# Diagonal blocks for the six lowest levels of a within-chunk attention

## The chip, the cores and the metric

The kernel runs on the 8 cores of one Trainium2 chip. Each core has a tensor engine (PE), a vector engine (DVE), a scalar engine (ACT), GpSimd (POOL) and a queue engine (SP) that issues the weight transfers. The metric is the device time of the slowest core in microseconds (us). Three runs of the kernel before gave 681.44, 682.58 and 685.19 us; the median is 682.58.

## The reference, cut to what matters

One decoder layer is computed for 2048 prompt tokens and 8 x 4 sample tokens, in float32. The part that the change touches is the recurrence of the HGRN2 heads, which the reference evaluates chunk by chunk:

```
b = jnp.cumsum(logf, axis=1)
decay = jnp.exp(jnp.where(causal[None, :, :, None, None], b[:, :, None] - b[:, None, :], -jnp.inf))
A = jnp.einsum('bthk,bshk,btshk->bhts', q, k, decay)
o = jnp.einsum('bhts,bshv->bthv', A, v) + jnp.einsum('bthk,bhkv->bthv', q * jnp.exp(b), S)
```

A is a causal score matrix of tokens t against tokens s, with a decay that depends on t, s and the feature k. Around it stand the input projection, a chunk-wise gated MLP, the output projection, an attention over 256 memory tokens and a feed-forward part. The results are y, the recurrent states, the memory keys and values and the normalised v rows.

## The kernel before, in words

Each core owns 256 prompt tokens and 4 sample tokens (260 columns, N) and computes everything for them; it also runs over the 1792 tokens before them to get the recurrent state. Weights come in pairs of 128x512 tiles by SP's queue, are split by ACT and DVE into a high and a low part, and each product is three matmuls (`passes`, line 338). The order of the work on each engine is written out by hand; counters (semaphores) join the engines.

The 256 own tokens are two chunks of 128 (NCH = 2), with 4 heads. The decay is a difference of prefix sums b, so A is built by levels. Level 0 is the diagonal s = t. At level l (1 to 7) the tokens are cut into blocks of w = 2^l; a score belongs to this level if s lies in the first half and t in the second half of the same block. With the prefix sum at the middle of the block as the reference point, both factors of the decay stay below one: DVE forms the arguments (`args`), ACT takes the exponentials (`level_decays`), DVE multiplies by k and q (`decayed`), into one of four buffers lvl.

- `level(l)` on PE (line 510): for each of the two chunks and four heads a 128x128 product of the level's keys and queries, all of it, into bank 4, 5 or 6 of PSUM. Each chunk of a level is a step; a step waits until the one three steps before has been taken out (`att_kept`).
- `keep(l)` on DVE (line 1261): for each chunk one copy under a mask (line 1268), 128 x 512 elements, which moves only the level's own scores from PSUM into att. att has been set to zero by GpSimd (line 304).
- The four sample tokens have 4x4 products of their own (line 555) and small masked copies (line 1315).

Around them on PE stand, in this order: levels 0 and 1 between the quarters of the zu projection, levels 2, 3, the sample levels and level 4, the first half of zg, transposes of the normalised v rows (line 566, which wait for those rows and for the copy of level 4), the third quarter of zg, the mixing matmuls (574 and 576), a cross term (583), the last quarter of zg, levels 5 to 7, transposes of the decayed keys (595) and the output matmuls (607 to 613), which read att and wait for all copies.

On DVE stand around the copies: after level 3's copy the Newton steps (1086 to 1088) and the normalisation of the v rows, then level 4's copy; later the bias of the mixing matmuls (1325), `decayed` of levels 5 to 7, level 5's copy, the scaling of the gate (1217), level 6's copy, the gating product (1343) and level 7's copy. GpSimd multiplies in between two tensors of 128x1040 (lines 311 and 312) and issues the loads of small constants at the start, among them the masks (line 292), and of the memory keys at the end of this part.

The masks and the level matmul in two lines:

```
masks.append((s // w == t // w) & (s % w < w // 2) & (t % w >= w // 2))
m = nc.tensor.matmul(ps[:, 4 + step % 3, h * P:h * P + P], keys[:, h, cols], queries[:, h, cols], start=True, stop=True)
```

## Time and profile before

| | |
|---|---|
| three runs | 681.44, 682.58, 685.19 us |
| span of the profiled execution, slowest core (1) | 675.0 us; the profile gives no other time for this execution |
| spans of the eight cores | 665.1 to 675.0 us |
| PE busy | 633.1 us (94%), weight loads 581.7 us (86%) |
| DVE busy | 390.8 us (58%) |
| ACT busy | 330.2 us (49%) |
| GpSimd busy | 22.7 us (3%) |
| transfers | 94.57 MB, mean 140 GB/s |
| mean granted clock of PE, core 1 | 0.974 of full speed |

The span runs from the first to the last instruction of a core. A matmul of float32 operands is recorded as two passes, each with a weight load and a matmul record; the passes overlap, so their spacing says more than the duration of one. In the granted clock 1.00 is 2.4 GHz and 0.50 is 1.2 GHz. The part of the program described above lies between about 300 and 367 us on core 1.

### The profile page before, as it was taken

The page shows a single profiled execution, that of the slowest core. Times are in us where ns is not written, and L with a number is a line of the kernel's source. Part 1 is how long each engine was busy: PE and PEld are TensorE (multiplying, and loading weights), DVE is VectorE, ACT ScalarE, POOL GpSimd, SP SyncE. Part 2 cuts the span into 40 slices and gives each one's busy share as a digit, 9 for nine tenths or more (in the row PEclk, how much of TensorE's full clock was granted, in tenths as well). Part 3 has the DMA queues.
Part 4 walks back from the last instruction along what each step waited for, and adds up shares of the span by engine and source line. Part 5 has one row for each costly group of instructions (what it writes and reads, how often), then busy time and mean ns, then how long its engine had stood idle before and what let it go on. Part 6 is the DMA issues. An engine that isn't in the chain of part 4 may idle for free.

```text
span 675.0 us, 10119 instructions; the slowest of 8 cores (665.1 to 675.0 us)
## 1 busy us (share of the span) xinstructions
PE 633.1 (94%) x4280; PEld 581.7 (86%) x4280; DVE 390.8 (58%) x509; ACT 330.2 (49%) x443; POOL 22.7 (3%) x37
## 2 busy tenths in 40 slices
PE   3799799999999999999999999799999999999994
PEld 3787677888878879999898989589999999999994
DVE  2684641436455444499987885534967565644456
ACT  3565642654655634684546461432655454433331
POOL 5000000000000000000300000000000000000000
PEclk9899989999999999999989999979999999999998
DMA  8599537322214120134123585024364646566631
GB/s 224 168 272 270 159 124 247 127 63 94 93 64 155 58 67 1 37 120 127 64 64 127 187 276 190 0 95 138 117 215 158 217 156 215 190 188 186 188 96 64
DMA packets 26588, 94.57 MB, mean 140 GB/s; under 512 B 3360, under 2 KB 4400, under 8 KB 25904
## 3 DMA queue, kind: packets, MB, share of 16 engines
q1 hardware_dynamic: 24272, 84.98, 40.1%
q0 software_dynamic: 2272, 8.95, 4.2%
q8 instruction: 34, 0.56, 0.3%
q14 instruction: 10, 0.08, 0.0%
HBM read 90.22 MB, written 3.69 MB: 139 GB/s over the span
## 4 chain that ended last, share of the span: by engine, by line
PE 78%; DVE 9%; DMA 6%; ACT 4%; issue 2%; DVEq 0%; SPq 0%; ACTq 0%
PE ps L338 67%; DMA w_raw<-in_w_all 6%; PE ps L462 2%; PE ps L682 1%; PE ps L524 1%; DVE w_lo L1074 1%; PE ps L654 1%; DVE res_lo L1071 1%; ACT w_hi L754 1%; PE ps L689 1%; DVE yt L1093 1%; PE ps L659 1%; PE ps L445 1%; PE ps L388 0%; PE ps L453 0%
## 5 line engine op out<-in xcount | busy, mean ns | idle before, releaser
L1074 DVE TENSOR_TENSOR w_lo<-w_raw,w_hi 128x1024 fp32r<-128x1024 f32 x104 | 124.7, 1224 | 97.4 <-ACT w_hi L754 97.0
L338 PE MATMUL ps<-a_lo,w_hi 128*128 128x260 f32 (+1 forms) x512 | 149.3, 292 | 16.6 <-DVE w_lo L1074 12.6
L754 ACT CAST w_hi<-w_raw 128x1024 fp32r<-128x1024 f32 x104 | 106.3, 1046 | 104.3 <-PE ps L338 55.0
L338 PE MATMUL ps<-a_hi,w_lo 128*128 128x260 f32 (+1 forms) x512 | 147.5, 288 | 0.0
L338 PE MATMUL ps<-a_hi,w_hi 128*128 128x260 f32 (+1 forms) x512 | 146.9, 287 | 0.0
L338 PEld LDWEIGHTS ps<-a_lo,w_hi 128*128 128x128 f32 x512 | 99.5, 194 | 18.3 <-DVE w_lo L1074 13.0
L338 PEld LDWEIGHTS ps<-a_hi,w_lo 128*128 128x128 f32 x512 | 99.5, 194 | 0.1
L338 PEld LDWEIGHTS ps<-a_hi,w_hi 128*128 128x128 f32 x512 | 99.4, 194 | 0.0
L338 PE MATMUL ps<-res_lo,xh 128*128 128x512 f32 x224 | 89.4, 399 | 1.1 <-DVE res_lo L1071 0.7
L338 PE MATMUL ps<-res_hi,xh 128*128 128x512 f32 x224 | 88.4, 395 | 0.0
L338 PE MATMUL ps<-res_hi,xl 128*128 128x512 f32 x224 | 88.3, 394 | 0.0
L338 PE MATMUL ps<-h_hi,w_hi 128*128 128x260 f32 x256 | 72.3, 282 | 0.0
L338 PE MATMUL ps<-h_lo,w_hi 128*128 128x260 f32 x256 | 72.2, 282 | 0.0
L338 PE MATMUL ps<-h_hi,w_lo 128*128 128x260 f32 x256 | 72.2, 282 | 0.0
L338 PEld LDWEIGHTS ps<-res_lo,xh 128*128 128x128 f32 x224 | 42.2, 188 | 12.3 <-DVE res_lo L1071 2.2
L338 PEld LDWEIGHTS ps<-res_hi,xh 128*128 128x128 f32 x224 | 42.2, 188 | 9.9
L338 PEld LDWEIGHTS ps<-res_hi,xl 128*128 128x128 f32 x224 | 42.2, 188 | 9.5
L338 PEld LDWEIGHTS ps<-h_hi,w_lo 128*128 128x128 f32 x256 | 48.2, 188 | 0.0
L338 PEld LDWEIGHTS ps<-h_lo,w_hi 128*128 128x128 f32 x256 | 48.2, 188 | 0.0
L338 PEld LDWEIGHTS ps<-h_hi,w_hi 128*128 128x128 f32 x256 | 48.2, 188 | 0.0
L338 PE MATMUL ps<-b_lo,w_hi 128*128 128x260 f32 x128 | 37.4, 292 | 1.6 <-DVE w_lo L1074 1.0
L338 PE MATMUL ps<-b_hi,w_lo 128*128 128x260 f32 x128 | 37.0, 289 | 0.0
(278 smaller groups left out, 999.4 us busy)
## 6 DMA issues: line engine op xcount, KB each, us to landing
w_raw<-in_w_all SPq DMA_DIRECT2D x128, 512.0 KB, 4.8
xr<-in_x_pre_t SPq DMA_DIRECT2D x14, 512.0 KB, 4.6
xn<-in_x_pre SPq DMA_DIRECT2D x14, 512.0 KB, 4.9
x<-in_x_own_t SPq DMA_DIRECT2D x1, 1040.0 KB, 7.8
x<-in_mem_t SPq DMA_DIRECT2D x4, 256.0 KB, 12.4
out_mk<-mk_out POOLq DMA_DIRECT2D x2, 512.0 KB, 6.9
out_mv<-x POOLq DMA_DIRECT2D x2, 512.0 KB, 5.2
mk<-out_mk POOLq DMA_DIRECT2D x1, 1024.0 KB, 8.7
```

What stands on the lines that cost most here:

```text
L338: m = nc.tensor.matmul(out, l, r, start=first and i == 0, stop=last and i == 2)
L445: nc.tensor.matmul(ps[:, 5, :], later[:], lf_lo[:, i % 2, :], start=(i == 0), stop=False, skip_group_check=True)
L462: m = nc.tensor.matmul(ps[:, 7, c], kd[:, i % 2, c], vp[:, i % 3, c], start=(i == 0 and h == 0), stop=(i == CH - 1), skip_group_check=True)
L524: m = nc.tensor.matmul(ps[:, 4 + step % 3, h * P:h * P + P], keys[:, h, cols], queries[:, h, cols], start=True, stop=True)
L654: m = nc.tensor.matmul(ps[:, 2 * c + h // 2, (h % 2) * NM:(h % 2) * NM + NM], q8[:, 2 * h + d, c * P:c * P + P], mk[:, 2 * h + d, :], star ...
L659: m = nc.tensor.matmul(ps[0:DS, 4 + h // 2, (h % 2) * NM:(h % 2) * NM + NM], q8[:, 2 * h + d, OWN:N], kt_s[:, 2 * h + d, :], start=(d == 0 ...
L682: m = nc.tensor.matmul(ps[:, i // 2, (i % 2) * OWN:(i % 2) * OWN + OWN], mv[:, t, c], p_t[:, h * MT + t, :], start=(t == 0), stop=(t == MT ...
L689: m = nc.tensor.matmul(ps[:, 7, i * DS:i * DS + DS], v_s[:, t, i * P:i * P + P], p_ts[:, h * MT + t, :], start=(t == 0), stop=(t == MT - 1))
L754: m = nc.scalar.copy(hi, w_raw[:, n % RAW])
L1071: m = nc.vector.scalar_tensor_tensor(lo[:, k, :], raw[:, k, :], g_mix[:, 2 * p + k:2 * p + k + 1], hi[:, k, :].bitcast(F32), ALU.mult, ALU ...
L1074: m = nc.vector.tensor_tensor(lo, raw, hi.bitcast(F32), ALU.subtract)
L1093: nc.vector.tensor_reduce(dst, src.rearrange("p k t -> p t k"), AX.X, ALU.add).then_inc(S(done), 1)
```

## The change: blocks of 32 for levels 0 to 5

Blocks of the levels 0 to 5 are at most 32 tokens wide, so all their scores lie in the four 32x32 blocks on the diagonal of a chunk's 128x128 matrix. The change computes only these. For each chunk, head and block one product with 32 stationary and 32 moving columns is written to the 32 partitions of its block, so that a level of both chunks and all heads fills 128 partitions x 256 elements of one bank. One masked copy of 128x256 takes them into a new tensor att_blocks, for all six levels. A level is one step now; levels 6 and 7 keep their two steps each (10 steps in all, before 16), and every wait is counted anew. GpSimd, once level 5's copy is done, copies att_blocks to the diagonal of att, in four copies of 32 partitions; the copies of levels 6 and 7 wait for this (`att_spread`). The mask table is split in two tables. Seven counters of the feature sums become one.

```diff
-        masks = sb("masks", [P, LEVELS, P])
+        masks = sb("masks", [P, LEVELS - SMALL, P])
+        block_masks = sb("block_masks", [P, SMALL, B])
+        att_blocks = sb("att_blocks", [P, NCH, H, B])
...
@@ gpsimd
             nc.gpsimd.memset(att_s[:], 0.0)
+            nc.gpsimd.memset(att_blocks[:], 0.0)
             nc.gpsimd.memset(att[:], 0.0).then_inc(S("att_zero"), 1)
...
-            pool.wait_ge(S("levels_done"), 2 * LEVELS)
+            pool.wait_ge(S("att_kept"), SMALL)
+            pool.wait_ge(S("att_zero"), 1)
+            for i in range(P // B):
+                rows = slice(i * B, i * B + B)
+                m = nc.gpsimd.tensor_copy(att[rows, 0:NCH, :, rows], att_blocks[rows])
+            m.then_inc(S("att_spread"), 1)
+            pool.wait_ge(S("levels_done"), STEPS)
...
@@ tensor, level(l)
+                keys, queries = (lvl[l % 4],) * 2 if l else (k_t, q_t)
+                if l < SMALL:
+                    if l >= 3:
+
+                        pe.wait_ge(S("att_kept"), l - 2)
+                    for c in range(NCH):
+                        for h in range(H):
+                            for i in range(P // B):
+                                cols = slice(c * P + i * B, c * P + i * B + B)
+                                m = nc.tensor.matmul(ps[i * B:i * B + B, 4 + l % 3, (c * H + h) * B:(c * H + h + 1) * B],
+                                                     keys[:, h, cols], queries[:, h, cols], start=True, stop=True)
+                    m.then_inc(S("levels_done"), 1)
+                    return
...
@@ vector, keep(l)
+                if l < SMALL:
+                    dve.wait_ge(S("levels_done"), l + 1)
+                    if l:
+                        dve.wait_ge(S("att_kept"), l)
+                    blocks = att_blocks[:].rearrange("p c h t -> p (c h) t")
+                    nc.vector.copy_predicated(blocks, block_masks[:, l:l + 1, :].bitcast(I32).to_broadcast([P, NCH * H, B]),
+                                              ps[:, 4 + l % 3, 0:NCH * H * B].rearrange("p (a t) -> p a t", t=B)
+                                              ).then_inc(S("att_kept"), 1)
+                    return
+                dve.wait_ge(S("att_spread"), 1)
```

Two places show what this moves. The first is PE's order from the sum of the second v statistic on, the levels 2 and 3 before (lvl2 and lvl3 are the levels' buffers, ps is PSUM, the last numbers are stationary by moving columns, and x3 is three more of the same):

```order
L388 MATMUL ps<-red1,ones 128x260 [waits ln_sum,vc_ready]
L524 MATMUL ps<-lvl2 128x128 [waits att_kept,lvl_ready,v_tok_ready]
L524 MATMUL ps<-lvl2 128x128 x3
L524 MATMUL ps<-lvl2 128x128 [waits att_kept]
...
L524 MATMUL ps<-lvl3 128x128 [waits att_kept,lvl_ready]
```

and the same place in the changed kernel:

```order
L405 MATMUL ps<-red1,ones 128x260 [waits ln_sum,vc_ready]
L542 MATMUL ps<-lvl2 32x32 [waits lvl_ready,v_tok_ready]
L542 MATMUL ps<-lvl2 32x32 x31
L542 MATMUL ps<-lvl3 32x32 [waits att_kept,lvl_ready]
L542 MATMUL ps<-lvl3 32x32 x31
```

Eight matmuls of 128 columns with a wait in front of each chunk have become 32 of 32 columns with one wait in front. The second place is DVE's order around level 5's copy, before (qe is the scaled query, e_last the decay of a whole chunk, gate the output gate, u the gated MLP's input):

```order
L1335 TENSOR_SCALAR qe<-qe,e_last 128x128 x4
L1268 COPY_PREDICATED att<-masks,ps 128x512 [waits att_kept,levels_done] x2
L1217 TENSOR_TENSOR gate<-ps,rb 128x1040 [waits w_used]
L1268 COPY_PREDICATED att<-masks,ps 128x512 [waits att_kept,levels_done] x2
L1343 TENSOR_TENSOR u<-u,tmp1 128x1040 [waits u_ready,mix_out]
```

and in the changed kernel:

```order
L1371 TENSOR_SCALAR qe<-qe,e_last 128x128 x4
L1295 COPY_PREDICATED att_blocks<-block_masks,ps 128x256 [waits att_kept,levels_done]
L1244 TENSOR_TENSOR gate<-ps,rb 128x1040 [waits w_used]
L1304 COPY_PREDICATED att<-masks,ps 128x512 [waits att_kept,levels_done,att_spread]
L1304 COPY_PREDICATED att<-masks,ps 128x512 [waits att_kept,levels_done]
L1379 TENSOR_TENSOR u<-u,tmp1 128x1040 [waits u_ready,mix_out]
```

Level 5's pair has become one copy of a quarter of the elements, and the first copy of level 6 has a wait for GpSimd that it did not have; only the scaling of the gate stands between the two.

## Rows read from the trace of the kernel before

**Rows 1.** The page: the chain that ended last, shares of the span by line.

```profile
PE ps L338 67%; DMA w_raw<-in_w_all 6%; PE ps L462 2%; PE ps L682 1%; PE ps L524 1%; DVE w_lo L1074 1%; PE ps L654 1%; DVE res_lo L1071 1%; ACT w_hi L754 1%; PE ps L689 1%; DVE yt L1093 1%; PE ps L659 1%; PE ps L445 1%; PE ps L388 0%; PE ps L453 0%
```

**Rows 2.** Timeline, PE, core 1: start us, us, line, out<-in, count [idle before <-releaser].

```profile
323.91 3.73 PE L524 MATMUL ps<-lvl 128*128 128x128 f32 x32
327.57 0.34 PE L555 MATMUL ps<-q_t,k_t 128*4 128x4 f32 x8
327.78 0.54 PE L555 MATMUL ps<-lvl 128*4 128x4 f32 x16
328.25 2.05 PE L524 MATMUL ps<-lvl 128*128 128x128 f32 x16
...
338.11 1.06 PE L566 MATMUL ps<-ident,vv 128*128 128x128 f32 x8 [2.04 <-DVE att L1268]
...
343.87 1.95 PE L574 MATMUL ps<-ws_t,vn_tok 128*128 128x128 f32 x16
...
359.35 0.46 PE L607 MATMUL ps<-att,v_tok 128*128 128x128 f32 x2 [0.56 <-issue]
```

**Rows 3.** Timeline, DVE, core 1, columns as above.

```profile
328.91 1.48 DVE L1086 SCALAR_TENSOR_TENSOR yt<-y 128x260 f32<-128x260 f32 x1
330.42 2.55 DVE L1087 TENSOR_TENSOR yt<-yt,var 128x260 f32<-128x260 f32 x1
...
336.63 1.33 DVE L1268 COPY_PREDICATED att<-masks,ps 128x512 f32<-128x512 int32 x2
...
346.91 1.29 DVE L1325 TENSOR_TENSOR tmp<-ps,bs_row 128x512 f32<-128x512 f32 x2 [2.71 <-PE ps L576]
...
353.18 1.34 DVE L1268 COPY_PREDICATED att<-masks,ps 128x512 f32<-128x512 int32 x2
354.40 1.24 DVE L1217 TENSOR_TENSOR gate<-ps,rb 128x1040 f32<-128x1040 f32 x1
355.54 1.33 DVE L1268 COPY_PREDICATED att<-masks,ps 128x512 f32<-128x512 int32 x2
...
357.90 1.35 DVE L1268 COPY_PREDICATED att<-masks,ps 128x512 f32<-128x512 int32 x2
```

**Rows 4.** Groups by line and shape, DVE: busy us, mean ns | idle before.

```profile
L1268 DVE COPY_PREDICATED att<-masks,ps 128x512 f32<-128x512 int32 x16 | 11.0, 733 | 0.8 <-PE ps L524 0.7
...
L1315 DVE COPY_PREDICATED att_s<-masks,ps 4x16 f32<-4x16 int32 x3 | 0.5, 160 | 0.1
```

**Rows 5.** Timeline, GpSimd, core 1.

```profile
4.06 0.54 POOL L292 DMA_DIRECT2D masks<-in_c_masks  x1
...
283.60 1.37 POOL L304 MEMSET att<- 128x1536 f32 x1
...
327.71 2.40 POOL L311 TENSOR_TENSOR kd_t<-kd_t,k_t 128x1040 f32<-128x1040 f32 x1 [19.48 <-ACT e_last L948]
330.07 2.62 POOL L312 TENSOR_TENSOR qe<-qe,q_t 128x1040 f32<-128x1040 f32 x1
```

**Rows 6.** Windows, PE, core 1: window, length, busy, granted clock, DMA share, GB/s.

```profile
340.00:343.00 3.00, 3.00 (x17) 0.58 0.61 87
...
452.00:455.00 3.00, 2.41 (x11) 0.50 0.00 0
```

**Rows 7.** Timeline, PE, core 4.

```profile
330.93 1.06 PE L566 MATMUL ps<-ident,vv 128*128 128x128 f32 x8 [2.05 <-DVE att L1268]
...
335.14 1.95 PE L574 MATMUL ps<-ws_t,vn_tok 128*128 128x128 f32 x16
```

**Rows 8.** Groups by line and shape, PE, the level matmuls.

```profile
L524 PE MATMUL ps<-lvl 128*128 128x128 f32 x112 | 13.8, 278 | 0.8 <-DVE att L1268 0.8
```

**Rows 9.** Windows, the stretch from 10 to 20 us.

```profile
10.00:20.00 10.00, 7.88 (x39) 0.91 0.99 318
```

**Rows 10.** The chain in order of time: start us, us, what.

```profile
9.95 13.08 DMA w_raw<-in_w_all
```

**Rows 11.** Timeline, PE, core 1, around 450 us.

```profile
449.41 4.67 PE L689 MATMUL ps<-p_ts,v_s 128*128 128x4 f32 x32
```

More of the change, by code:

```diff
@@ L45 @@
 LEVELS = 8
+SMALL = 6
+B = 32
+STEPS = SMALL + 2 * (LEVELS - SMALL)
 CV_BANKS = ((2, 7), (5, 6))
@@ L48 @@
 Y_PIECES = ((0, 3), (3, 6), (6, 8))
-KD_BANKS = (3, 7, 4 + (2 * LEVELS - 3) % 3)
+KD_BANKS = (3, 7, 4 + (STEPS - 3) % 3)
+SUMS = ("mem", "xo", "ln_mean", "ln_var", "x2", "x3", "y")
 EPS = 1e-6
@@ L213, in by_block, with step_of @@
             return t[:, :, 0:n].rearrange("p h (n w) -> p h n w", w=w)
+        def step_of(l, c):
+            return l if l < SMALL else SMALL + 2 * (l - SMALL) + c
         def level_cols(l):
@@ L285, in _ @@
                 for dst, src in ((g_mix[:], I["g_mix"]), (ident[:], I["c_ident"]), (tri[:], I["c_tri"]), (tril[:], I["c_tril"]),
-                                 (masks[:], I["c_masks"]), (lbp_t[:], I["lb_t"]),
+                                 (masks[:], I["c_masks"]), (block_masks[:], I["c_block_masks"]), (lbp_t[:], I["lb_t"]),
                                  (lb_row[:], I["lb_rows"][0:1, :].broadcast_to([P, HW])),
@@ L382, in need, with sum_features @@
                     pe.wait_ge(S("h_lo"), k // 4 + 1)
-            def sum_features(t, bank, n, ready, count, done):
+            def sum_features(t, bank, n, ready, count):
                 pe.wait_ge(S(ready), count)
@@ L515, in level @@
                     pe.wait_ge(S("q_ready"), 1)
+                keys, queries = (lvl[l % 4],) * 2 if l else (k_t, q_t)
[10 more added lines that the diff above has]
+                    return
                 for c in range(NCH):
-                    step = 2 * l + c
-                    if step >= 3:
-                        pe.wait_ge(S("att_kept"), step - 2)
+                    step = step_of(l, c)
+                    pe.wait_ge(S("att_kept"), step - 2)
                     cols = slice(c * P, c * P + P)
                     for h in range(H):
-                        keys, queries = (lvl[l % 4],) * 2 if l else (k_t, q_t)
                         m = nc.tensor.matmul(ps[:, 4 + step % 3, h * P:h * P + P], keys[:, h, cols], queries[:, h, cols],
@@ L562, in _ @@
             pe.wait_ge(S("vn_ready"), 1)
-            pe.wait_ge(S("att_kept"), 10)
+            pe.wait_ge(S("att_kept"), 5)
             for c in range(NCH):
@@ L1261, in keep @@
             def keep(l):
+                if l < SMALL:
[8 more added lines that the diff above has]
+                dve.wait_ge(S("att_spread"), 1)
                 for c in range(NCH):
-                    i = 2 * l + c
+                    i = step_of(l, c)
                     dve.wait_ge(S("levels_done"), i + 1)
-                    if l:
-                        dve.wait_ge(S("att_kept"), i - 1)
-                    nc.vector.copy_predicated(att[:, c], masks[:, l:l + 1, :].bitcast(I32).to_broadcast([P, H, P]),
+                    dve.wait_ge(S("att_kept"), i - 1)
+                    nc.vector.copy_predicated(att[:, c], masks[:, l - SMALL:l - SMALL + 1, :].bitcast(I32).to_broadcast([P, H, P]),
                                               ps[:, 4 + i % 3, :].rearrange("p (h t) -> p h t", t=P)).then_inc(S("att_kept"), 1)
@@ L1314, in _ @@
             for l in range(3):
-                step(nc.vector.copy_predicated(att_s[:], masks[0:DS, l:l + 1, 0:DS].bitcast(I32).to_broadcast([DS, H, DS]),
+                step(nc.vector.copy_predicated(att_s[:], block_masks[0:DS, l:l + 1, 0:DS].bitcast(I32).to_broadcast([DS, H, DS]),
                                                ps[0:DS, 7, l * H * DS:(l + 1) * H * DS].rearrange("p (h t) -> p h t", t=DS)))
@@ L1536 @@
         "ln_v_b": columns(a["ln_v_b"][0]), "b_s": a["b_s"][0].reshape(1, G * P), "w_s_t": a["w_s"][0].transpose(2, 0, 1),
-        "c_ident": s == t, "c_ones": s < P + t, "c_tri": s > t, "c_tril": s <= t, "c_masks": np.stack(masks, 1),
+        "c_ident": s == t, "c_ones": s < P + t, "c_tri": s > t, "c_tril": s <= t, "c_masks": np.stack(masks[SMALL:], 1),
+        "c_block_masks": np.stack([m[s, s // B * B + np.arange(B)[None, :]] for m in masks[:SMALL]], 1),
         "g_final": columns(a["g_final"]),
```

50 lines of the change are left out of this document (25 added, 25 removed).

## The prediction

> **What bounds the kernel now.** I read the page's chain of waits first [rows 1]: line 338, the matmul helper of TensorE (PE), alone carries 67% of the chain that ends last. So what the change does to PE's own time, or to PE's waits, counts in full; work of the other engines counts only where PE waits for it. Next I read PE's timeline around the change [rows 2]. It shows no idle time in brackets from 323.91 until 338.11; there PE has stood 2.04 us, released by DVE's line 1268, the masked copy of level 4. A gap of 0.56 us follows ahead of the output matmuls at 359.35. Then I read DVE's timeline against it [rows 3]: DVE stands 2.71 us for the mixing matmuls, starts at 346.91, and from there works without a gap up to the last masked copy, which ends at 359.25, 0.1 us ahead of the output matmuls. So two places hang on DVE: the copy of level 4, and the whole stretch 346.91 to 359.25. The levels 0 and 1 lie inside PE's unbroken work.
>
> **The masked copies.** Sixteen copies of 128x512 cost 733 ns each, a masked copy of 16 elements 160 ns [rows 4]. The slope is (733 - 160) / 496 = 1.16 ns an element, so one 128x256 copy costs 160 + 240 x 1.16 = 0.44 us, and a low level falls from a pair of 1.33 us to 0.44: 0.89 us off DVE six times. Where does that reach PE?
> - Levels 0 and 1: nowhere, PE does not wait there.
> - Levels 2 and 3: nowhere. After them DVE's Newton steps take 1.48 and 2.55 us [rows 3] and end 0.28 us behind GpSimd's two products, which run from 327.71 to 330.11 and 332.69 [rows 5]. An earlier DVE waits for the same products. Where this cover is missing it would be 0.8 us.
> - Level 4: in full. The transposes leave at 337.2 instead of 338.11: -0.89.
> - Level 5: its pair at 353.18 lies in DVE's closed chain: -0.89, against which stands the new wait.
>
> **The new wait.** The copies of levels 6 and 7 now wait until GpSimd, released by level 5's copy, has spread the blocks in four copies of 32 partitions x 256 elements. Behind the waiting instruction stand on DVE the copies of levels 6 and 7 and the gating product, and PE's last level matmul, the key transposes and the output wait for those. The trace shows no such GpSimd copy. Nearest rows: a memset of 1536 elements takes 1.37 us (0.89 ns an element), a two-input product of 1040 takes 2.40 (2.3 ns) [rows 5]. Four copies one after another then take 4 x (0.1 + 0.23) = 1.3 us or 4 x (0.1 + 0.59) = 2.8; beside one another, since they touch different partitions, as little as one of them, 0.33. Two hand-overs of about 0.15 us each come on top (a copy that ends at 337.96 lets PE start at 338.11). In the meantime DVE scales the gate, 1.14 us to the next start [rows 3]. So DVE waits between 0 and 2.0 us; I take the memset, the row with no second input: 1.3 + 0.3 - 1.15 = 0.45. Level 5 together: -0.89 + 0.45 = -0.44 us, bounds -0.9 to +1.1. GpSimd's key loads wait for the output matmuls anyway, so the spread delays nothing in its own queue.
>
> **The clock.** After the 2.04 us of idle time and the transposes the granted clock of core 1 fell from 2.4 to 1.2 GHz; 340 to 343 shows 0.58 [rows 6]. From the transposes to the mixing matmuls core 1 took 338.11 to 343.87 = 5.76 us [rows 2], core 4, on which it did not fall, 330.93 to 335.14 = 4.21 after 2.05 us of idle time [rows 7]. A fall costs 1.55 us. Since the same idle time gave a fall on one core and none on another, an idle time of 1.2 us makes it less likely and does not exclude it. Bounds 0 and -1.55; I take -0.7.
>
> **The matmuls.** A level of 8 full matmuls is 16 recorded passes; 32 of them start within 323.91 to 327.57, 0.114 us apart, 1.83 us a level [rows 2]. It becomes 32 small matmuls, 64 passes of 32 stationary and 32 moving columns. The nearest row is the sample levels, 4 by 4 columns: 24 passes between 327.57 and 328.25, 0.028 us each [rows 2]. That is also a quarter of 0.114, as a quarter of the columns would give. A level then takes 64 x 0.028 = 1.8 us: nothing won, nothing lost. From above: if loading and streaming do not overlap for small tiles, 2 x 0.0285 = 0.057 a pass and 3.65 us a level; with the cost of a full pass 7.3 us. From below: a floor of 0.025, 0.2 us less a level. I take 0.
>
> The sample levels stand between full matmuls, and the next full pass starts 0.68 us later with no gap behind [rows 2]; I count no price for the change of tile shape. The Trainium skill (TensorEngine Tiling (Array Packing), Key Properties) says that changing the tiling mode drains TensorE. By it a pass ahead of a switch would take its whole 278 ns [rows 8] before the next starts, not 0.114 us; with the four switches of levels 0 and 1 on PE's path the sum would be 0.6 us worse, and the trace shows no such gap.
>
> **The constants.** The mask table shrinks from 512 KB to 128 + 96. Its load is issued at 4.06 us; from 10 to 20 the DMA engines are 0.99 busy at 318 GB/s, and from 9.95 the chain waits 13.08 us for weights [rows 9, 10]. 288 KB less at 318 GB/s is 0.9 us; whether the last piece of the chain comes that much earlier is open: 0 to -0.9, I take -0.4. The added DMA issue, 0.54 us like the one of the masks [rows 5], stands in GpSimd's queue ahead of work that waits for the memory keys; without that cover it costs these 0.54. The seven sum counters that become one rise in the order in which they are awaited, so they cost nothing.
>
> **Sum** against the profiled execution, whose span is 675.0: -0.89 - 0.44 - 0.7 + 0 - 0.4 = -2.4, thus 672.6. The median run, 682.58, is 7.6 us above this span; the page gives no other time for the profiled one, so I carry 7.6 over: **680.2 us**.
>
> **Rivals.**
> - *Slower: small passes do not overlap.* At 0.057 us levels 0 and 1 cost 2 x 1.83 = +3.7 on PE's path. Levels 2 to 4 cost 5.5, of which the idle 2.04 hides as much, and the 0.89 is then lost with it: +3.4. Level 5's copy starts at 354.4, +1.2 - 0.89 + 0.45 = +0.8. With the clock and the constants as above: +6.8, 689.4 us. It turns slower from about 0.040 us a pass, where 128 passes of levels 0 and 1 and the uncovered part of 192 eat the 2.4. Against it: 0.028 for the 4-column passes. For it: those load and stream eight times less.
> - *The clock falls in the small levels.* From 449.41 PE has matmuls of four columns, 4.67 us of them without a gap [rows 11], and yet 452 to 455 is at 0.50 [rows 6]. Should 6 us of quarter-width matmuls (levels 2 to 4) be taken the same way, the next full matmuls cost 1.55 more; 1.15 of it is hidden in the idle time that is left, and the 0.7 is lost: -1.3, 681.3 us.
> - *The spread is the bound,* at the product's rate: +1.1 instead of -0.44: 681.7 us.
> - *All bounds on the good side:* -0.89 - 0.9 - 1.55 - 0.9 - 0.4 = -4.6: 678.0 us.
> - *The four column groups compute at once,* so that four passes take the time of one: a level costs 0.46 us, levels 0 and 1 give 2.7 more: 677.5 us. The 0.028 of passes with almost no columns speaks against it, as a floor for each start. The Trainium skill (TensorEngine Tiling (Array Packing), Theoretical Speedup) promises up to 4 times for such tiles; that is this case.
>
> **How the numbers follow.** Chances: the forecast 0.45, the slower case 0.12, the clock 0.10, the spread 0.10, the good side 0.15, the groups at once 0.05, something else 0.03. About 0.5%, 3.4 us, is what a measurement of this kernel can tell from no change; the three runs before reach from 681.44 to 685.19. Faster by more than that means below 679.2: a quarter of the forecast, most of the good side and the groups, 0.29. Slower, above 686.0: the 0.12. The rest, 0.59, is no change. The forecast's own range is 678.0 to 682.5; down towards the groups and up past clock, spread and the scatter of the runs I take 677.2 to 684.8, which leaves out the slower case.
>
> **What would show it.** In the profile after: masked copies of 128x256 near 0.44 us; 64 level passes in about 1.8 us; the transposes of the normalised values released about 0.9 us nearer to the matmuls before them; the granted clock full behind them; four GpSimd copies of about 0.3 us and a wait on DVE for them of about 0.45; the first weights about 0.4 us earlier. The prediction is wrong if a small pass takes more than 0.04 us, if the spread takes over 2.5 us, or if the clock falls during the small levels.

## The result and the profile after

The changed kernel takes 678.97 us (median of 7 runs, 675.16 to 679.88), the kernel before, in the same rounds, 682.72 us (7 runs, 681.44 to 685.19). The ratio is 0.9922 with a 95% interval of 0.9905 to 0.9940: 5.3 us less, between 4.1 and 6.5. It is faster by more than 0.5%. The forecast of 680.2 us lies 0.3 us above the slowest of these runs, and what it expected to win was 2.4 us. The interval leaves that out; something gave about 3 us that the forecast had at nothing.

To find the place I cut the stretch that the change touches at five marks in PE's timeline: the first pass of level 0, the first transpose of v, the first transpose of the normalised rows vn, the first mixing matmul, the first output matmul. Each length below is the mean over the eight cores of the difference between two first starts, in us.

| kernel | level 0 to v | v to vn | vn to mixing | mixing to output |
|---|---|---|---|---|
| before | 9.34 | 21.68 | 5.20 | 15.47 |
| after | 7.69 | 19.41 | 4.62 | 15.59 |
| difference | -1.65 | -2.27 | -0.58 | +0.12 |
| forecast for it | 0 | -0.89 | -0.7 | -0.44 |

Two of the four are far off, both towards less. The rows say why. First PE's timeline of the changed kernel, core 1, columns as in [rows 2]:

```profile
302.77 0.80 PE L542 MATMUL ps<-q_t,k_t 128*32 128x32 f32 x64
...
306.86 0.76 PE L542 MATMUL ps<-lvl 128*32 128x32 f32 x64
...
318.10 1.33 PE L542 MATMUL ps<-lvl 128*32 128x32 f32 x126
...
319.86 0.74 PE L542 MATMUL ps<-lvl 128*32 128x32 f32 x61
...
324.08 0.39 PE L355 MATMUL ps<-a_hi,w_hi 128*128 128x260 f32 x1 [1.59 <-issue]
...
329.94 1.06 PE L593 MATMUL ps<-ident,vv 128*128 128x128 f32 x8 [1.53 <-DVE att_blocks L1295]
...
334.16 1.95 PE L601 MATMUL ps<-ws_t,vn_tok 128*128 128x128 f32 x16
...
349.52 0.46 PE L634 MATMUL ps<-att,v_tok 128*128 128x128 f32 x2 [0.56 <-issue]
```

A level of 64 small passes is over in 0.76 us, and 0.70 us after its first pass the next matmul starts: 0.011 us a pass, where [rows 2] has 3.73 us for two levels. The prediction took 0.028 a pass, and so no gain. New is a gap of 1.59 us put down to "issue", in the projection that follows levels 2 to 4 (experiment 3). The transposes of vn still wait for the copy of level 4, 1.53 us instead of 2.04.

DVE's and then GpSimd's timeline, same core, against [rows 3, 5]:

```profile
318.91 0.45 DVE L1295 COPY_PREDICATED att_blocks<-block_masks,ps 128x256 f32<-128x256 int32 x1 [0.27 <-PE ps L542]
...
320.73 0.42 DVE L1113 SCALAR_TENSOR_TENSOR yt<-y 128x260 f32<-128x260 f32 x1
321.18 0.43 DVE L1114 TENSOR_TENSOR yt<-yt,var 128x260 f32<-128x260 f32 x1
...
322.11 3.31 DVE L1344 TENSOR_TENSOR vv<-vv,y 128x1040 f32<-128x1040 f32 x1
325.46 3.39 DVE L1346 TENSOR_SCALAR vv<-vv,lng,lnb 128x260 f32<-128x260 f32 x4
...
343.47 0.44 DVE L1295 COPY_PREDICATED att_blocks<-block_masks,ps 128x256 f32<-128x256 int32 x1
343.80 1.24 DVE L1244 TENSOR_TENSOR gate<-ps,rb 128x1040 f32<-128x1040 f32 x1
345.71 1.34 DVE L1304 COPY_PREDICATED att<-masks,ps 128x512 f32<-128x512 int32 x2 [0.67 <-POOL att L331]
```

```profile
321.77 2.55 POOL L322 TENSOR_TENSOR kd_t<-kd_t,k_t 128x1040 f32<-128x1040 f32 x1 [18.05 <-ACT e_last L975]
324.29 3.43 POOL L323 TENSOR_TENSOR qe<-qe,q_t 128x1040 f32<-128x1040 f32 x1
...
343.98 1.69 POOL L331 COPY att<-att_blocks 32x256 f32<-32x256 f32 x4 [14.09 <-DVE att_blocks L1295]
```

The Newton steps, 1.48 and 2.55 us in [rows 3], take 0.42 and 0.43: they now run before GpSimd's products start. The collision has moved to the two steps on vn, 3.31 and 3.39 us, which take 1.24 and 1.39 where no product lies beside them (experiment 5). The spread takes 1.69 us and DVE waits 0.67 us for it.

In this profile all eight cores also show stretches at a granted clock of about 0.8, which the profile of before does not. They are not the change's doing (experiment 1). Two experiments below, late_and_first and keep5_first, are read by their stretches alone, because the kernel before itself took 686 to 727 us in their rounds with several cores at a lower clock; the ratio of 0.9718 (0.9632 to 0.9803) that keep5_first got there is not used.

### The profile page after: what moved, and what is told of

The parts are those of the page before. It is cut to its first block, busy times and chain, and to the rows that moved or that the text cites. A ratio compares the mean times of both kernels' runs of the same rounds, so it can differ in the third digit from the quotient of the medians.

```text
span 675.8 us, 10691 instructions; the slowest of 8 cores (662.2 to 675.8 us)
## 1 busy us (share of the span) xinstructions
PE 635.3 (94%) x4568; PEld 584.7 (87%) x4568; DVE 387.5 (57%) x503; ACT 331.3 (49%) x443; POOL 26.1 (4%) x43
## 4 chain that ended last, share of the span: by engine, by line
PE 80%; DVE 6%; ACT 4%; issue 4%; DMA 3%; POOL 1%; DVEq 0%; SPq 0%; ACTq 0%; POOLq 0%
PE ps L355 71%; DMA w_raw<-in_w_all 3%; PE ps L479 2%; PE ps L709 1%; DVE w_lo L1101 1%; PE ps L681 1%; ACT w_hi L781 1%; DVE yt L1120 1%; PE ps L686 1%; PE ps L462 1%; POOL qe L323 1%; PE ps L463 0%; PE ps L405 0%; PE ps L470 0%; PE ps L471 0%
## 5 line engine op out<-in xcount | busy, mean ns | idle before, releaser
L355 PE MATMUL ps<-a_lo,w_hi 128*128 128x260 f32 (+1 forms) x512 | 153.0, 299 | 18.4 <-DVE w_lo L1101 14.3
L355 PE MATMUL ps<-a_hi,w_hi 128*128 128x260 f32 (+1 forms) x512 | 151.0, 295 | 1.0 <-issue 1.0
L355 PE MATMUL ps<-a_hi,w_lo 128*128 128x260 f32 (+1 forms) x512 | 151.3, 296 | 0.0
L355 PEld LDWEIGHTS ps<-a_lo,w_hi 128*128 128x128 f32 x512 | 104.7, 204 | 20.3 <-DVE w_lo L1101 14.7
L355 PEld LDWEIGHTS ps<-a_hi,w_hi 128*128 128x128 f32 x512 | 104.8, 205 | 1.2 <-issue 1.2
L355 PEld LDWEIGHTS ps<-a_hi,w_lo 128*128 128x128 f32 x512 | 104.6, 204 | 0.1
L355 PEld LDWEIGHTS ps<-res_lo,xh 128*128 128x128 f32 x224 | 42.3, 189 | 10.4 <-DVE res_lo L1098 0.9
L355 PE MATMUL ps<-b_lo,w_hi 128*128 128x260 f32 x128 | 38.8, 303 | 0.8 <-DVE b_lo L1490 0.6
```

What stands on the lines that cost most here:

```text
L355: m = nc.tensor.matmul(out, l, r, start=first and i == 0, stop=last and i == 2)
```

## The experiments

Theory: the whole surplus has one root, the short pass. Neighbours that write different quarters of the 128 output partitions compute at once. Rival one: the gain comes from the copies alone (a quarter of the elements) and the matmuls give nothing. Rival two: the pass is short for some other reason, whoever its neighbour is. Two more questions came from the rows: what DVE's collision with GpSimd costs now, and what the wait for the spread costs. The table gives every run; the lengths are means over eight cores as above, the ratio is to the kernel before in the same rounds.

| run | level 0 to v | v to vn | vn to mixing | mixing to output | ratio (95%) |
|---|---|---|---|---|---|
| before_again | 9.34 | 21.68 | 5.01 | 15.48 | one run, 675.13 us |
| blocks_only | 7.71 | 22.78 | 5.93 | 15.48 | 0.9982 (0.9961 to 1.0002) |
| thrice_01 | 14.89 | 19.42 | 5.57 | 15.35 | 1.0020 (1.0004 to 1.0036) |
| thrice_234 | 7.72 | 29.86 | 4.19 | 15.70 | 1.0063 (1.0037 to 1.0088) |
| after_again | 7.71 | 19.42 | 4.41 | 15.47 | 0.9909 (0.9887 to 0.9930) |
| same_group | 9.76 | 20.74 | 4.21 | 15.36 | 0.9947 (0.9925 to 0.9969) |
| products_later | 7.72 | 17.70 | 4.19 | 16.08 | 0.9899 (0.9878 to 0.9921) |
| later_and_first | 7.71 | 17.38 | 4.19 | 17.14 | 0.9886 (0.9861 to 0.9911) |
| late_and_first | 7.72 | 17.25 | 6.15 | 14.98 | none |
| keep5_first | 7.71 | 19.42 | 4.60 | 15.00 | not used |
| one_late_and_first | 7.72 | 17.57 | 5.48 | 14.97 | 0.9889 (0.9860 to 0.9917) |
| keep5_again | 7.71 | 19.78 | 4.79 | 14.96 | 0.9907 (0.9885 to 0.9929) |

**1. Both kernels once more.**

> The kernel before, unchanged, profiled beside the others of this group. Theory: the stretches at a granted clock of 0.81 that the changed kernel's profile shows (20 us around 290, and several between 369 and 572 us) belong to the load of all cores and not to the change, so they stand here too, and the mean clock is near 0.95 and not 0.975. Rival: the small matmuls bring them on; then this profile shows none, as the one before did. Either way the segments from level 0 to the transposes of v (9.3 us), from there to the transposes of the normalised v (21.7) and from the mixing matmuls to the output matmuls (15.5) stay as they were.

> The changed kernel once more, word for word, on the chip and in the rounds of the experiments beside it. Two questions. First the size: 0.992 of the kernel before if the gain belongs to the kernel. Second the long stretches at a granted clock of 0.81 that all eight cores showed in the profile of the changed kernel and no core showed in that of the kernel before. Theory one, they belong to the chip or the moment: then no core shows them here, the segment from the scores to the last normalisation takes 240 to 242 us as before, and the mean clock is 0.97 to 0.98. Theory two, they come with the changed kernel: then they are here again, that segment takes 244 to 248 us, and the change is worth more than it was measured at wherever they do not appear.

The stretches come out again within 0.21 us for both kernels, and the changed kernel is again 0.991. The clock is theory one: windows of PE in the changed kernel, core 1, in the first profile and then in the repetition (columns: window, length, then busy time and count of PE, its weight loads, DVE, ACT and GpSimd, granted clock, DMA share, GB/s).

```profile
283.00:300.00 17.00, 17.00 (x130) 17.00 (x129) 14.93 (x19) 13.75 (x17) 0.00 (x0) 0.82 0.39 124
```

```profile
283.00:300.00 17.00, 17.00 (x144) 17.00 (x144) 15.37 (x25) 14.47 (x17) 0.00 (x0) 1.00 0.40 126
```

0.82 in the one, 1.00 in the other, with the same work. From the first score matmul to the last normalisation the repetition takes 240.6 us, like the two profiles of the kernel before (241.1 and 240.6); the first profile of the changed kernel had 245.3 there. It is no effect of the change; whether of the chip or of the moment stays open.

**2. Only the smaller matmuls.** In the kernel before, levels 0 to 5 write four 32x32 blocks at their place on the diagonal; all copies stay as they were, and nothing is spread.

```diff
+                        if l < 6:
+                            for i in range(4):
+                                t = c * P + 32 * i
+                                m = nc.tensor.matmul(ps[32 * i:32 * i + 32, 4 + step % 3, h * P + 32 * i:h * P + 32 * i + 32],
+                                                     keys[:, h, t:t + 32], queries[:, h, t:t + 32], start=True, stop=True)
+                            continue
```

> The kernel before, with only PE's part of the change: levels 0 to 5 compute 32x32 blocks, each straight into its place on the diagonal of the full 128x128 result, and all copies, masks and waits stay as they were, without GpSimd's spread. Theory (PE's time in levels 0 and 1 is a third of the gain, the earlier start of the Newton steps and the shorter copies the rest): level 0 to the transposes of v 7.6 us in place of 9.3; from there to the transposes of the normalised v 21.5 (before 21.7, changed kernel 19.4), as the long copies of levels 2 and 3 still hold the Newton steps until GpSimd's products run; mixing to output matmuls 15.5; the ratio to before about 0.997. First rival (all of the gain is PE's): 0.992, and 19.4 in the second segment. Second rival (all of it is DVE's copies): 1.000 and 9.3 in the first segment.

The first stretch gets the whole gain (7.71), so that gain is the matmuls' and not the copies'. But the second, expected at 21.5, is longer than before, 22.78, and PE waits in it (core 0; then GpSimd's first product there):

```profile
319.08 0.46 PE L527 MATMUL ps<-lvl 128*32 128x32 f32 x32 [1.27 <-DVE att L1274]
...
331.96 1.94 PE L572 MATMUL ps<-ident,vv 128*128 128x128 f32 x8 [4.07 <-DVE att L1274]
```

```profile
321.51 2.44 POOL L311 TENSOR_TENSOR kd_t<-kd_t,k_t 128x1040 f32<-128x1040 f32 x1 [19.02 <-ACT e_last L954]
```

PE, done sooner, now stands 1.27 us at the old pair of copies ahead of the next half level, and 4.07 us ahead of the transposes of vn. DVE has kept its long copies and has come forward less than PE, so what hangs on DVE comes later as PE sees it: the product starts 321.51 - 309.17 = 12.34 us behind the first transpose of v, 1.07 more than before (11.27, worked out below), and the stretch is 1.1 us longer. Around those 4 us of idle time the granted clock falls (0.60 from 332 to 338 us on core 0), and seven of eight cores take 5.5 to 6.7 us from vn to the mixing matmuls. Small matmuls without small copies win nothing that can be measured. What the small copies are worth without short passes is seen in experiment 4.

**3. Levels three times over.** The loop over the chunks runs three times in levels 0 and 1, or in levels 2 to 4; each result is simply written again.

```diff
-                    for c in range(NCH):
+                    for c in [c for _ in range(3 if 2 <= l <= 4 else 1) for c in range(NCH)]:
```

> The changed kernel, in which levels 0 and 1 compute each of their small products three times over, so that PE spends about as long on them as before (2.0 us a level at 0.011 us a pass, before 1.83). Theory: these two levels stand on PE's path, so level 0 to the transposes of v goes from 7.65 to about 10.1 us, the other segments stay at 19.4 and 15.4, and the time is 2.4 us longer than the changed kernel's: ratio to before about 0.996. Rival (the two levels were hidden beside DVE): 0.992.

> The changed kernel, in which levels 2, 3 and 4 compute each of their small products three times over. PE's 4 us more there fit almost wholly into time in which PE stood still later. Theory: levels 2 and 3 end later, so DVE's copies and the Newton steps behind them start at about 325.5 in place of 322.9 and again fall beside GpSimd's products (from 323.9); transposes of v to transposes of the normalised v goes from 19.4 to about 20.8 us (21.7 less the 0.89 of the one shorter copy), and the time is 1.4 us longer than the changed kernel's: ratio about 0.994. Rival (the shorter copies alone make the gain there): 19.4 and 0.992.

Both missed, on the slow side. Levels 0 and 1 three times over were expected to cost 2.4 us (at 0.70 us a level it would be 4 x 0.7 = 2.8) and cost 7.2; in the other run the middle stretch was expected to grow by 1.4 us and grew by 10.4. PE's timeline, core 1, of the second run:

```profile
319.74 2.21 PE L542 MATMUL ps<-lvl 128*32 128x32 f32 x231
...
325.92 1.93 PE L542 MATMUL ps<-lvl 128*32 128x32 f32 x128 [3.97 <-issue]
...
329.65 0.58 PE L542 MATMUL ps<-lvl 128*32 128x32 f32 x25 [1.80 <-issue]
```

The passes themselves go on at 2.21 / 231 = 0.0096 us. After 231 of them PE stands 3.97 us with no wait that the profile shows. The changed kernel's "issue" gap of 1.59 us, which follows the 216 passes of levels 2 to 4 and the samples after a few full matmuls, looks like the same thing. The likely reading is that PE runs through its instructions faster than they are brought in. The page counts 39 packets on the instruction queue here, 36 for the changed kernel and 34 before, and a window of the DMA view from 323.40 to 324.40, inside the standstill, has one of them:

```profile
q8 instruction: 39, 0.64, 0.4%
```

```profile
q8 instruction: 1, 0.02, 5.6%
```

The times of these packets in the traces bear the reading out. On core 1 of this run such a packet of 16 KB ends at 324.35 and PE goes on at 325.92; the next ends at 328.14 and PE goes on at 329.65. In both profiles of the changed kernel, on all eight cores, PE goes on 1.2 to 1.5 us behind the end of such a packet, and so it does behind every unnamed standstill of over 0.6 us in this part of the two runs with levels three times over (1.1 to 1.6 us). The transposes of vn, which wait for DVE, follow the last packet at 3.3 to 4.2 us in the changed kernel. In same_group (experiment 4), with as many passes but slower ones, there is no such gap. What in the path of an instruction takes these 1.2 to 1.5 us is not shown. So these runs did not measure the passes as I wanted; they measured this limit.

**4. Same work, another neighbour.** The block index becomes the outermost loop, so that 8 matmuls in a row, 16 recorded passes, write the same 32 partitions.

```diff
-                    for c in range(NCH):
-                        for h in range(H):
-                            for i in range(P // B):
+                    for i in range(P // B):
+                        for c in range(NCH):
+                            for h in range(H):
```

> The changed kernel with the three loops around the small matmuls of levels 0 to 5 in another order: the block index outermost, so that the 16 matmuls of one block index, which all write the same 32 output partitions, come one behind another, where the changed kernel goes round the four block indices of one head and chunk. The work and the number of instructions are the same. Theory one, four neighbours compute at once because they use four different quarters of the array's columns: then a matmul's neighbours now wait for it, start to start goes from 0.011 us to somewhere between 0.028 us (the pass that the prediction took) and 0.057 us, a level takes 1.8 to 3.6 us instead of 0.7, the stretch from level 0 to the transposes of v grows from 7.65 us by 1.5 to 5, and the ratio is 0.995 to 1.003. Theory two, a 32-column pass is simply that short, whoever its neighbour is: a level stays at 0.7 to 0.8 us, the stretch at 7.65 us, the ratio at 0.992.

Theory one. PE, DVE and GpSimd, core 1:

```profile
298.76 1.91 PE L542 MATMUL ps<-q_t,k_t 128*32 128x32 f32 x64
...
329.25 1.06 PE L593 MATMUL ps<-ident,vv 128*128 128x128 f32 x8 [1.46 <-DVE att_blocks L1295]
```

```profile
318.04 0.45 DVE L1295 COPY_PREDICATED att_blocks<-block_masks,ps 128x256 f32<-128x256 int32 x1 [1.41 <-PE ps L542]
...
320.00 2.42 DVE L1113 SCALAR_TENSOR_TENSOR yt<-y 128x260 f32<-128x260 f32 x1
322.45 2.55 DVE L1114 TENSOR_TENSOR yt<-yt,var 128x260 f32<-128x260 f32 x1
```

```profile
319.74 2.38 POOL L322 TENSOR_TENSOR kd_t<-kd_t,k_t 128x1040 f32<-128x1040 f32 x1 [19.94 <-ACT e_last L975]
```

A level takes 1.91 us, and 125 passes of the next two 3.44: 3.44 / 125 = 0.0275 us, 2.5 times the 0.011 of the changed kernel. This is the pass that the prediction took from the sample levels, 0.028. And with it the rest of the prediction's world comes back: DVE waits 1.41 us for the matmuls of level 2, the Newton steps meet GpSimd's product again (2.42 and 2.55, as in [rows 3]), and the stretch from v to vn is 21.68 - 20.74 = 0.94 us shorter than before, the 0.89 of level 4's copy. The first stretch is even 0.4 us longer than before. Against the changed kernel the order of the loops alone is worth 1.32 + 2.05 = 3.4 us of stretches, and 0.9947 against 0.9909 of the time, 2.6 us. So rival two is out, and of rival one half remains: with passes as slow as forecast, the change still gives 0.5% of the time, and the short passes give the rest of the 0.9%. The profile's 1.47 us at most ahead of the transposes left the clock up on all eight cores.

The Trainium skill (TensorEngine Tiling (Array Packing), Key Properties) says that different tiles of the array can load weights and multiply in parallel. The trace agrees: 0.011 us a pass on four different quarters, 0.0275 on the same one, which is 2.5 times and not four.

**5. GpSimd's products moved.** In four runs GpSimd's products, or one of them, start later: both behind the split of zg's weights (products_later and later_and_first), both behind vn (late_and_first), or only the second behind vn (one_late_and_first). The runs with "first" in their name also move level 5's copy ahead of the scaling of the queries.

```diff
+            pool.wait_ge(S("w_lo"), FIRST["zg"] + 4)
             nc.gpsimd.tensor_tensor(kd_t[:], kd_t[:], k_t[:], ALU.mult).then_inc(S("kd_own_ready"), 1)
...
+            keep(5)
             for h in range(H):
                 m = nc.vector.tensor_scalar(qe[:, h, P:OWN], qe[:, h, P:OWN], e_last[:, h, 0:1], None, ALU.mult)
             m.then_inc(S("qe_scaled"), 1)
-            keep(5)
```

> The changed kernel with one wait more on GpSimd: its two products (the exponential factors times keys and queries) start when VectorE has finished splitting the weights of the third small projection, not when ScalarE has finished the exponential. In the changed kernel they lie beside VectorE's two steps on vn, which take 3.33 and 3.40 us there. Theory one, the two engines slow one another down when both read two operands from SBUF: then the two steps take 1.24 and 1.4 us, vn is there 4 us earlier, TensorE's wait of 1.5 to 2.2 us ahead of the transposes of vn goes, and the stretch from the transposes of v to those of vn takes 17.2 to 17.9 us instead of 19.4; the products then lie beside VectorE's six steps on the factors of level 5 and stretch these, ahead of a wait of 2.8 us for TensorE that absorbs it. The ratio is 0.989 to 0.9905. Theory two, the end of that stretch is set by TensorE's own work and its instructions: then vn comes earlier and the transposes do not, the stretch stays at 19 us or more, and the ratio at 0.992. Theory three, the products, now later, hold up the factors of level 5 by more than the wait absorbs: the stretch from the transposes of vn to the output matmuls grows by over 1 us, and the ratio is 0.993 or more.

> As the run with GpSimd's products later, and on VectorE the copy of level 5's blocks ahead of the scaling of the queries instead of behind it, so that GpSimd's spread starts 0.87 us earlier and VectorE's wait for it, 0.67 us in the changed kernel, goes. Theory one, that wait stands on the path to the output matmuls: the stretch from the mixing matmuls to the output matmuls goes from 15.35 us to 14.7 to 14.9, and the ratio is 0.0007 to 0.001 under that of products_later, a version ahead of both kernels at 0.988 to 0.9895. Theory two, the output matmuls wait for something else there (the last projection's product, or TensorE's own queue): the wait is gone and the stretch stays at 15.3 us, the ratio as that of products_later.

DVE, GpSimd and PE of products_later, core 1:

```profile
325.95 1.24 DVE L1345 TENSOR_TENSOR vv<-vv,y 128x1040 f32<-128x1040 f32 x1
327.23 1.39 DVE L1347 TENSOR_SCALAR vv<-vv,lng,lnb 128x260 f32<-128x260 f32 x4
```

```profile
332.38 5.71 POOL L323 TENSOR_TENSOR kd_t<-kd_t,k_t 128x1040 f32<-128x1040 f32 x1 [24.68 <-DVE w_lo L1099]
338.05 2.38 POOL L324 TENSOR_TENSOR qe<-qe,q_t 128x1040 f32<-128x1040 f32 x1
```

```profile
327.90 0.39 PE L356 MATMUL ps<-a_hi,w_hi 128*128 128x260 f32 x1 [1.57 <-issue]
...
332.07 1.04 PE L594 MATMUL ps<-ident,vv 128*128 128x128 f32 x8
...
340.57 1.14 PE L611 MATMUL ps<-qe,kd_t 128*128 128x128 f32 x8 [1.38 <-POOL qe L324]
```

The two steps on vn take 1.24 and 1.39 us, and the transposes of vn wait for nothing any more; the stretch falls by 1.7 us against the changed kernel, and no core takes more than 4.3 us from vn to the mixing matmuls. Now the "issue" gap of 1.57 us stands on the path. But the products wait for DVE in turn: the first stands 5.71 us beside the factors of level 5, six steps of DVE in a row that end at 335.81, 2.28 us ahead of the product's end, and PE, 1.38 us late for the state matmuls, gives 0.6 back (1.7 in later_and_first, whose last stretch was expected at 14.7 to 14.9 us and took 17.1). All three theories of that run had a part: the first gave the stretch, the second shows in the gap that now stands on the path, the third took from the gain.

The Trainium skill (SBUF — State Buffer, "SBUF: two separate sides") states that DVE and GpSimd share one pair of ports as an exclusive lock held for a whole instruction. The rows agree: in the changed kernel the step at 322.11 ends at 325.42, 1.10 us after GpSimd's product at 321.77 has (1.24 is its length alone), and the next product ends at 327.72, 2.30 us after that step (2.38 alone).

> The changed kernel with two edits of order. GpSimd's two products wait until VectorE has finished vn, so that they no longer lie beside the two steps on vn; and they start some 6 us earlier than in the runs with the products later, where one of them stood 5.7 us beside VectorE's factors and TensorE then waited 2.4 us for the second. VectorE copies level 5's blocks ahead of the scaling of the queries. Theory one, with the products in between both give: the stretch from the transposes of v to those of vn is 16.6 to 18.3 us as with the products later, the products (2.4 us each alone) lie beside VectorE's split of the weights and lengthen that by up to 4.8 us, which the wait of 2.4 to 2.8 us for the mixing matmuls and the shorter stretch ahead absorb in part, TensorE does not wait for the products, and the stretch from the mixing matmuls to the output matmuls is 14.7 to 15.4 us: 0.987 to 0.9885 of the kernel before. Theory two, what vn gains is lost again on VectorE, whose split of the weights and factors of level 5 then end later: the last stretch grows to 16 to 18 us as it did on most cores with the products later, and the ratio is 0.989 to 0.991.

> The changed kernel with level 5's copy ahead of VectorE's scaling of the queries, and of GpSimd's two products only the second, the queries', behind vn; the keys' product stays where the changed kernel has it and meets the first of VectorE's two steps on vn. With both products behind vn, VectorE's split of the weights took 6.45 us instead of 2.73 and TensorE waited 1.4 us for it. Theory one, the steps on vn have about 2 us to spare, because TensorE's own matmuls end only then, and one product uses up just that: the first step takes 3.3 us, the second 1.4, the stretch from the transposes of v to those of vn is 17 to 17.8 us, the split of the weights takes 5 us, TensorE waits less than 0.5 us for it, and the transposes of vn to the output matmuls take 19.3 to 19.8 us, where the changed kernel takes 19.4 and 19.55: 0.987 to 0.9885 of the kernel before. Theory two, the queries' product is held up by VectorE as the keys' was when it stood 5.7 us: then TensorE waits for it ahead of the state matmuls, that last sum is 21 us or more, and the ratio is 0.99.

Behind vn both products lie beside the split of the weights. DVE and PE of late_and_first, core 2:

```profile
323.49 6.45 DVE L1098 SCALAR_TENSOR_TENSOR w_lo<-w_raw,g_mix,w_hi 128x512 fp32r<-128x512 f32 x4
```

```profile
328.67 0.39 PE L355 MATMUL ps<-a_lo,w_hi 128*128 128x260 f32 x1 [1.38 <-DVE w_lo L1098]
```

6.45 us instead of 2.73, and PE waits 1.38 for the third quarter of zg. With only one product behind vn the split takes 4.18 us and PE still waits 1.14 there, where under 0.5 was expected. From the first transpose of vn to the output matmuls that run takes 5.48 + 14.97 = 20.45 us, the changed kernel 4.41 + 15.47 = 19.88: of the 1.8 us that vn gains, 0.6 goes back. The places differ in who pays: the two steps on vn 4.1 us in the changed kernel (3.31 + 3.39 instead of 1.24 + 1.39), the split of the weights 3.7 in late_and_first, the product itself 3.3 in products_later. The three variants with a ratio end between 0.9886 and 0.9899, all with intervals that overlap that of the changed kernel (0.9909). They are ahead of the kernel before; that they beat the changed one is likely by their stretches (1.3 us for one_late_and_first) and not settled by their times.

**6. Level 5's copy first, alone.**

> The changed kernel with the copy of level 5's blocks ahead of VectorE's scaling of the queries, and nothing else. Theory one, the wait for GpSimd's spread, 0.67 us on VectorE, is what holds the last two levels' copies and through them the output matmuls: the wait goes, the stretch from the mixing matmuls to the output matmuls falls from 15.35 to 14.7 to 14.9 us on all cores without a fall of the clock, and the kernel is 0.0005 to 0.001 better than the changed one, 0.990 to 0.9905 of the kernel before. Theory two, VectorE's copy of level 5 then waits for TensorE instead, as it did for 1.2 to 2 us in the runs with the products later, and the stretch stays at 15.2 to 15.4 us, the ratio at 0.991.

> The kernel with level 5's copy first once more, since the time of the kernel before scattered by 40 us in the rounds it was measured against. In its profile the wait for the spread had gone and the stretch from the mixing matmuls to the output matmuls was 15.0 us instead of 15.35. Theory one, these 0.35 us are all that the wait was worth: 0.990 to 0.991 of the kernel before, 0.0005 under the changed kernel, which this measurement cannot tell from none. Theory two, the copy's place also changes what runs behind it: then the ratio is under 0.989 or over 0.992.

DVE, core 1, first run:

```profile
345.97 0.44 DVE L1295 COPY_PREDICATED att_blocks<-block_masks,ps 128x256 f32<-128x256 int32 x1
346.30 1.27 DVE L1372 TENSOR_SCALAR qe<-qe,e_last 128x128 f32<-128x128 f32 x4
347.49 1.23 DVE L1244 TENSOR_TENSOR gate<-ps,rb 128x1040 f32<-128x1040 f32 x1
348.64 1.32 DVE L1304 COPY_PREDICATED att<-masks,ps 128x512 f32<-128x512 int32 x2
```

The wait of 0.67 us is gone and the stretch is 14.9 to 15.0 on all cores, twice. It fell by 0.35 from the usual 15.35, not by 0.67: the scaling of the queries takes 1.27 us beside GpSimd's copies and 0.87 without. The wait stands on the path, as theory one has it, and about half of it comes back in that scaling. As a time it is 0.9907, not told apart from 0.9909.

## Why the prediction was right, and where it was not

**The time** was inside the range, and the sign was right; the size was half. The chance of faster was 0.29, with no change the likeliest. That the range holds the time is in part luck: two terms taken as nothing missed the same way, by 1.65 and 1.34 us, and by the ratio, 5.3 us under the 682.58 that it started from, the time is 677.3, a tenth above the range's lower end.

**The pass** is the step that failed. The prediction took 0.028 us from the sample levels [rows 2] and made each level cost what it cost before. In the changed kernel it is 0.011, so levels 0 and 1, "nothing won", gave 1.65 us. The row was not wrong, it was the row of another case: the sample passes all write the same four partitions, and same_group shows that passes on one quarter of the array do cost 0.0275. The rival "the four column groups compute at once", put at 0.05, is what happened, with less than its four times. It counted 0.46 us for a level, and a level takes 0.70 from its first pass to the next matmul; levels 0 and 1 gave 1.65 instead of 2.7. Rows of a second profile of the changed kernel (PE, core 1) show where some of the rest stayed:

```profile
304.05 0.76 PE L542 MATMUL ps<-q_t,k_t 128*32 128x32 f32 x64
305.01 0.39 PE L355 MATMUL ps<-a_lo,w_hi 128*128 128x260 f32 x1 [0.20 <-DVE v_t L1244]
...
307.87 0.28 PE L355 MATMUL ps<-a_hi,w_hi 128*128 128x260 f32 x1
308.08 0.76 PE L542 MATMUL ps<-lvl 128*32 128x32 f32 x64
308.78 0.39 PE L355 MATMUL ps<-a_lo,w_hi 128*128 128x260 f32 x1
```

Level 0 is done so early that the next projection waits for DVE's v_t. And between the full pass at 307.87 and the first small one lie 0.21 us, where full passes follow one another at 0.12: the change of tile shape, for which the prediction counted no price, costs about 0.09 us here.

**Levels 2 and 3, "nowhere",** failed too. I took GpSimd's products for a barrier behind which an earlier DVE only waits longer, and gave 0.8 us for the case without it. They start at the same distance behind the first transpose of v in both kernels. Before, on core 1 (PE, then DVE; the product is in [rows 5]), and after:

```profile
316.44 1.03 PE L540 MATMUL ps<-ident,v_t 128*128 128x128 f32 x8
```

```profile
334.74 1.39 DVE L1310 TENSOR_SCALAR vv<-vv,lng,lnb 128x260 f32<-128x260 f32 x4
```

```profile
310.54 1.04 PE L567 MATMUL ps<-ident,v_t 128*128 128x128 f32 x8
```

That is 327.71 - 316.44 = 11.27 us before and 321.77 - 310.54 = 11.23 after. The equal distance is a coincidence, as the 12.34 of blocks_only shows. But DVE, no longer held up by copies and level 2's matmuls, gets the Newton steps done ahead of them and one step on vn between them. So vn ends 334.74 + 1.39 - 327.71 = 8.42 us behind the start of the first product before, and 325.46 + 3.39 - 321.77 = 7.08 after: 1.34 us, which with the 0.89 of level 4's copy make the -2.27 of the second stretch. In same_group the Newton steps meet the products as before and the 1.3 is missing: the second miss hangs on the first.

**Level 4's copy, -0.89,** held: 0.94 in same_group, where it stands alone. The masked copy itself was 0.44 in the forecast and is 0.44 to 0.45 in the rows above.

**Level 5,** forecast at -0.44, gave about -0.12 (15.47 to 15.35 on cores whose clock did not fall there). The copy gave its 0.89, but the spread took 1.69 us instead of 1.3, DVE's wait was 0.67 instead of 0.45, and from the start of the gate's scaling to the next copy it is 1.91 us instead of 1.14, 0.77 more.

**The clock,** forecast at -0.7, gave -0.58, and some of that is luck. The forecast had PE's idle time fall to 1.2 us; it is 1.49 to 2.18 on the eight cores, 1.70 in the mean. The reasoning that a shorter idle time makes the fall rarer is borne out by counting cores with 5.5 us or more from vn to the mixing matmuls: seven of eight in blocks_only (2.80 to 4.09 us idle on these) and in thrice_01 (2.40 to 3.21), five and four before (2.03 to 2.07), two and one after (1.49 to 2.18), none in same_group (1.45 to 1.47) and none in products_later (no idle time). The edge is not sharp: one core of keep5_again kept the clock behind 2.61 us, five cores of it and of keep5_first lost it behind 2.59 to 2.65. Two windows of the changed kernel, core 0 with a fall behind 2.18 us and core 1 without behind 1.53:

```profile
332.90:337.00 4.10, 4.10 (x25) 3.76 (x24) 4.10 (x8) 2.44 (x3) 0.00 (x0) 0.62 0.30 33
```

```profile
332.90:337.00 4.10, 4.10 (x36) 3.98 (x35) 3.14 (x6) 3.11 (x4) 0.00 (x0) 1.00 0.85 143
```

The rival in which the clock falls during the small levels did not come: 319 to 322 on core 1 is at 1.00.

**The constants,** forecast at -0.4: the first matmul starts 9.83 to 10.19 us into the span in the eleven profiles with the new tables, 10.18 to 10.54 in the three with the old (means over eight cores). About -0.3 between the means, with cores that differ by 2 us among themselves, so likely and not shown.

The stretches and the constants add up to -1.65 - 2.27 - 0.58 + 0.12 - 0.3 = -4.7 us, inside the measured 4.1 to 6.5.

## What to carry to other kernels

A price for a small matmul is read from passes that use the array as yours will: passes in a row on one quarter of the columns cost 0.0275 us each here and passes on different quarters 0.011, so the order of the loops around them was worth 0.4% of 0.9%. Make the consumers smaller together with the producer, or PE's saved time comes back as idle time and, with it, a lower clock. And another engine that yours collides with is not a barrier: ask which instruction will meet it once yours starts earlier.

## What the runs showed of the hardware that I had not expected

- Some 200 small passes in a row at about 0.01 us are followed by a standstill of PE: 1.6 us in the changed kernel, 4.0 us behind 231 in a row (core 1). It ends 1.1 to 1.6 us behind a packet on the instruction queue each time.
- GpSimd and DVE hold each other up in both directions: a product of 2.38 us took 5.71, a DVE step of 1.24 took 3.31, a group of four DVE steps 6.45 instead of 2.73.
- In one profile all cores ran stretches of up to 29 us at a granted clock of about 0.81, with the same work that went at 1.00 in another.
